# Order of the last two output products of the gated mixer in an eight-core decoder trunk, and the home of the last gated tile

### What is the reference?

```python
def spatial_gating_mixer(z, ln_g, ln_b, w_s, b_s):
    u, v = jnp.split(z, 2, axis=-1)
    v = layernorm(v, ln_g, ln_b)
    vc = v.reshape(bsz, s // 128, 128, 4, e // 4)
    w = w_s * mask                                   # (group, t, s), lower-triangular
    mixed = jnp.einsum('gts,bnsgd->bntgd', w, vc) + b_s.T[None, None, :, :, None]
    return u * mixed.reshape(bsz, s, e)

# layer 1; x is (8, 4096, 1024)
h = rmsnorm(x, norm_mix_g) * (1.0 + sc1) + sh1
z = gelu(h @ w_in1 + b_in1)                          # 1024 -> 2048, u and v
x = x + g1 * (spatial_gating_mixer(z, ...) @ w_out1)
h = rmsnorm(x, norm_ffn_g) * (1.0 + sc2) + sh2
x = x + g2 * (square(relu(h @ w_ff1)) @ w_ff2)
```

### What does the change do?

The output product of the next-to-last tile (ti = 6) gets a key 24 later than before, which places it behind the spatial products of the last tile. As the last tile's gating would then have to wait until that product has read ymix, it writes its products over uT, the factor that it reads; the last output product reads them there. All gating products of the last tile go to GpSimd; none goes to VectorE. The number and size of the operations stay as they were.

```diff
+                ym, yb = (uT, ub) if ti + 1 == ntiles else (ymix, ymb)
...
-                    two = ti + 1 == ntiles and ec % 2
-                    G.add("dve" if two else "pool", lambda e, ec=ec, q=q: e.tensor_tensor(
-                        out=ymix[:, ec, :], in0=t1[:, q, :], in1=uT[:, ec, :], op=ALU.mult), [t1b[q], ub[ec]], [ymb[ec]],
+                    two = False
+                    G.add("dve" if two else "pool", lambda e, ec=ec, q=q, ym=ym: e.tensor_tensor(
+                        out=ym[:, ec, :], in0=t1[:, q, :], in1=uT[:, ec, :], op=ALU.mult), [t1b[q], ub[ec]], [yb[ec]],
                           k, c_dve(512) if two else c_pool2(512))
                 for c in range(8):
-                    k = b + T1 + 6 + 1.75 * c
+                    k = b + T1 + (30 if ti + 2 == ntiles else 6) + 1.75 * c
                     B = bank("main")
                     wv, wb = wout[c // 4]
-                    pe([(lambda e, kk=kk, c=c, B=B, wv=wv: e.matmul(
-                        bk(B), wv[:, kk, (c % 4) * 128:(c % 4) * 128 + 128], ymix[:, kk, :], start=kk == 0,
-                        stop=kk == 7), [wb, ymb[kk]], c_mm(512)) for kk in range(8)], [B], k)
+                    pe([(lambda e, kk=kk, c=c, B=B, wv=wv, ym=ym: e.matmul(
+                        bk(B), wv[:, kk, (c % 4) * 128:(c % 4) * 128 + 128], ym[:, kk, :], start=kk == 0,
+                        stop=kk == 7), [wb, yb[kk]], c_mm(512)) for kk in range(8)], [B], k)
```

### What did one profiled run look like?

One profiled execution on the slowest core, in us unless ns is written; L12 is line 12 of the kernel. 1 busy time (PEld: TensorE's weight loads), 2 busy tenths in 40 slices (PEclk: granted clock), 3 DMA queues, 4 the chain that ended last, 5 costly groups with the idle time before them and its releaser, 6 DMA issues.

```text
span 2664.8 us, 53173 instructions; the slowest of 8 cores (2655.8 to 2664.8 us)
## 1 busy us (share of the span) xinstructions
PE 2563.7 (96%) x18204; PEld 1684.9 (63%) x18204; DVE 1872.8 (70%) x3391; ACT 1486.2 (56%) x2477; POOL 853.9 (32%) x952
## 2 busy tenths in 40 slices
PE   3999999999999999999999999998999999999998
PEld 1444454445666666788887444444766666788887
DVE  3577777777655666887887677776655656787887
ACT  4777777784545553343434676644545553545544
POOL 4555555542533440000002354412434440112111
PEclk9999999999999999999999999999999999999999
DMA  9844444449366348754538666553254336332431
GB/s 191 149 139 112 112 112 109 103 98 199 89 148 147 101 120 149 179 132 131 146 108 171 179 180 190 146 156 110 87 144 134 96 116 152 92 118 80 134 106 64
DMA packets 126426, 348.34 MB, mean 131 GB/s; under 512 B 13904, under 2 KB 16464, under 8 KB 115280
## 3 DMA queue, kind: packets, MB, share of 16 engines
q1 hardware_dynamic: 106464, 265.77, 32.9%
q0 software_dynamic: 19152, 78.65, 18.1%
q10 hardware_dynamic: 544, 0.52, 0.1%
HBM read 301.90 MB, written 117.44 MB: 157 GB/s over the span
## 4 chain that ended last, share of the span: by engine, by line
PE 79%; DMA 7%; POOL 4%; issue 3%; ACT 3%; DVE 3%; SPq 0%; DVEq 0%; ACTq 0%; POOLq 0%
PE ps L750 25%; PE ps L1328 14%; PE ps L1371 14%; PE ps L1233 10%; PE ps L1639 4%; PE ps L1584 3%; PE ps L1018 3%; POOL sb_arena L699 2%; DMA sb_arena<-xs 2%; PE ps L1193 2%; DMA xs<-sb_arena 2%; PE ps L991 2%; DMA sb_arena<-w_in 1%; DMA sb_arena<-x 1%; DMA sb_arena<-w_ff 1%
## 5 line engine op out<-in xcount | busy, mean ns | idle before, releaser
L750 PE MATMUL ps<-sb_arena 128*128 128x512 bf16 x4096 | 923.0, 381 | 6.5 <-DMA sb_arena<-w_in 6.5
L750 PEld LDWEIGHTS ps<-sb_arena 128*128 128x128 bf16 x4096 | 396.2, 98 | 463.8 <-issue 13.7
L699 POOL TENSOR_TENSOR sb_arena<-sb_arena 128x512 f32<-128x512 f32 (+1 forms) x259 | 357.1, 1379 | 795.9 <-ACT sb_arena L696 772.0
L1328 PE MATMUL ps<-sb_arena 128*128 128x256 bf16 x3584 | 402.9, 274 | 5.4 <-DVE sb_arena L1213 5.3
L1371 PE MATMUL ps<-sb_arena 128*128 128x256 bf16 x3584 | 398.6, 273 | 4.7 <-DVE sb_arena L1378 4.7
L1328 PEld LDWEIGHTS ps<-sb_arena 128*128 128x128 bf16 x3584 | 351.7, 98 | 57.3 <-issue 8.1
L1371 PEld LDWEIGHTS ps<-sb_arena 128*128 128x128 bf16 x3584 | 350.4, 98 | 46.8 <-issue 5.7
L1233 PE MATMUL ps<-sb_arena 128*128 128x256 bf16 x3136 | 351.9, 272 | 2.1 <-DVE sb_arena L1248 1.6
L1207 ACT ACTIVATE sb_arena<-ps 128x512 f32<-128x512 f32 x288 | 170.7, 594 | 292.8 <-PE ps L750 211.3
L1233 PEld LDWEIGHTS ps<-sb_arena 128*128 128x128 bf16 x3136 | 304.9, 98 | 43.3 <-issue 8.0
L1340 DVE SCALAR_TENSOR_TENSOR sb_arena<-ps,sb_arena 128x256 f32<-128x256 f32 x640 | 261.1, 474 | 87.3 <-PE ps L1328 86.2
(11 more groups left out here) (152 smaller groups left out, 3066.8 us busy)
## 6 DMA issues: line engine op xcount, KB each, us to landing
xs<-sb_arena SPq DMA_DIRECT2D x320, 256.0 KB, 4.5
sb_arena<-xs SPq DMA_DIRECT2D x160, 512.0 KB, 6.5
sb_arena<-w_ff POOLq DMA_DIRECT2D x32, 1024.0 KB, 12.9
sb_arena<-ada_w POOLq DMA_DIRECT2D x72, 256.0 KB, 4.9
sb_arena<-x SPq DMA_DIRECT2D x64, 256.0 KB, 3.9
hs<-sb_arena SPq DMA_DIRECT2D x16, 1024.0 KB, 12.8
sb_arena<-hs SPq DMA_DIRECT2D x16, 1024.0 KB, 5.2
sb_arena<-xs SPq DMA_DIRECT2D x64, 256.0 KB, 4.6
```

The lines of the kernel that those rows point to most:

```text
L699: G.add(adds, lambda e, c=c, to=to: e.tensor_tensor(out=to, in0=dst, in1=tmp[:, c % 2, :], op=ALU.add), [b_dst, tmpb[c % 2]], [b_to], key, ...
L750: parts = [(lambda e, kc=kc: e.matmul(bk(B), w[:, kc, col0:col0 + 128], hT[:, kc, :], start=kc == 0, stop=kc == 7), [wb, hb[kc]], c_mm(512 ...
L1328: parts.append((lambda e, m=m, fc=fc, h=h, r=r: e.matmul(bk(Bm)[:, h * H:(h + 1) * H], w[:, fc, m * 128:(m + 1) * 128], r, start=h == 0 an ...
```

### How fast was the old version?

| what | value |
|---|---|
| median of 3 runs | 2672.01 us (2668.89 to 2953.2) |
| profiled execution: own time, span of its slowest core | 2666.36 us, 2664.8 us |
| spans of the 8 cores | 2655.8 to 2664.8 us |
| TensorE busy | 2563.7 us, 96% of the span |
| VectorE, ScalarE, GpSimd busy | 70%, 56%, 32% |
| chain of waits that ended last | TensorE 79%, DMA 7%, GpSimd 4%, ScalarE 3%, VectorE 3% |

### What was expected?

TensorE was taken to bound the kernel where the change acts, except at the gated mixer's end, where the last output product waits for gating. 2672.0 - 12.7 gives 2659.3, or 2659 us, range 2652 to 2667.

### Did it help?

Run time stayed within half a per cent, down by 0.41%.

| | before | after |
|---|---|---|
| median | 2674.38 us | 2664.87 us |
| ratio, with its 95% interval | | 0.9959 (0.9942 to 0.9975) |
| profiled execution: own time, span of its slowest core | 2666.36 us, 2664.8 us | 2656.2 us, 2654.7 us |
| spans of the 8 cores | 2655.8 to 2664.8 us | 2640.6 to 2654.7 us |
| TensorE busy | 2563.7 us | 2563.2 us |

The change saves 0.41%, some 11 us (0.0041 x 2674). TensorE does the same work as before; most of what went is time in which it waited.

A forecast was written before the change was run, and what follows sets the result against it.

The forecast's parts named there:

- A change over 2%: Whole kernel: nearly excluded, since 12.7 us is half a per cent of the time whichever way it goes.
- The term of 12.7 us: End of the gated mixer: about 12.7 of the last output product's 26.5 us are a wait for gating, nearly all gained.
- That the moved product covers the gating: Last tile: eight GpSimd gatings, 9.3 to 13.4 us, should hide beside about 17 us of spatial and moved products.
- The feared late MLP input: MLP start, near 1818.3: if the input's steps stayed where they were (complete 1823.1), about 5 us lost, 8 kept.
- the way to a slower end: Crowded VectorE falls behind its list, delaying spatial products, gating and MLP input; two stalls of about 8 us give some 2675.

### Why was the prediction right?

The prediction of 2659 us, 2652 to 2667, held: 2664.87 us. It had taken 12.7 us from a median of 2672.0, a ratio of 0.9952; measured was 0.9959 (0.9942 to 0.9975). Of the 5.6 us by which the time lies above 2659.3, 2.4 are the base, whose median over more executions was 2674.38. A change over 2% was rightly called nearly excluded.

**The main cause.** The last tile's output product stood waiting for the eight products of spatial mixing with u ("gating"). TensorE takes its list in order, and nothing stood between the spatial products and this one to fill the time. The output product of the tile before, moved into that wait, filled it. From the spatial products of the next-to-last tile to the MLP's second matrix, the same matmuls took 101.1 to 102.6 us on the eight cores before (median 101.8) and 88.4 us on every core after. With the last gating left out and the old order kept, they took 88.4 us too (ratio of the whole time 0.9944, 0.9923 to 0.9964), so the wait was worth 13.4 us and nothing of it is left.

**The term of 12.7 us.** The prediction read it, on core 3, as 26.5 us of the last output product, less 13.8 us of work at TensorE's pace, and called all of it a wait. On core 3 the stretch just named was 101.1 us, the shortest of the eight, and 101.1 - 88.4 is 12.7 us; in the median of the cores the saving is 13.4. The idle time in the trace is only 9.2 us of it. About 1.3 us more is the lower clock in the first of the 57 matmuls that ran in a row behind the wait (13.6 us, where they take 12.3 at full pace), and some 2 us that seven matmuls ran alone, at 0.38 or 0.58 us each, where 0.216 is the pace in a row. The prediction had 15.3 us too for the work, by the pace of those 57, and chose 13.8 without a reason; the lower clock is the reason. Reading the cost as span less work at full pace caught all three; the sum of the idle times would have missed a quarter.

**Moving, not making faster.** The change also writes the last gating over u and gives all of it to GpSimd. With both, but the moved product back in its old place, the ratio was 0.9999 (0.998 to 1.0018). With the move and the writing over u, and the gating still alternating between GpSimd and VectorE, it was 0.9959 (0.994 to 0.9977), and the stretch 88.4 us. Writing over u is what lets gating and the moved product overlap: with the move alone, which differs from the kernel just told of only in that both products share one tile, GpSimd's first gating waited some 9.5 us until the moved product had read it, the stretch took 96.4 us, and 8.0 of the 13.4 us were lost again.

**That the moved product covers the gating** was right, but with less to spare than the prediction made of it. It allowed about 17 us of cover, the spatial and the moved products together, for 9.3 to 13.4 us of gating. On core 5 the two together took 15.6 us (1791.4 to 1807.0). Gating took 11.0 us, but began late: the first two groups of the moved product (3.5 us) ran before the first spatial product, at 1794.9, and the normalised v that this reads was complete only at 1794.0. Ahead of it VectorE's list had four sums of MLP weights, the last two of which waited for a transfer until 1788.3; without them it could have come at most 1.0 us earlier, as a result of ScalarE that it needs was ready only at 1789.7. The last gated block was ready 0.8 us before its matmul wanted it.

**The feared late MLP input.** The prediction allowed that the MLP's first normalised input, complete only at 1823.1 us before, might stay there, at a cost of 5 us of the gain. It did not: the input's norm matmul moved from 1803.1 to 1791.2 us with the rest, and the input was complete at 1814.2, 6.7 us before the MLP's first matmul. Nor did VectorE fall so far behind that TensorE had to wait, the way to a slower end; the v and u products ran back to back without idle time.

**What stays open.** The whole time fell by some 11 us, with 6.7 to 15.5 us as its interval; the 13.4 us of the stretch lie within it, and the runs do not tell whether the rest of the kernel gave any of it back.

### What carries over to other kernels?

Where a pipelined loop ends, look for the last iteration's chain of small steps with nothing behind it, and keep back an independent piece of the iteration before to put there. It must have the length of the chain (13.8 us of product for 11.0 us of gating here), and the two should share no buffer: without a second home for the gated tile, 60% of the gain in this stretch was lost. Price such a wait as the span less the work at its pace, not as the sum of the idle times.

### What did the runs show of the hardware?

The wait cost clock as well. Windows of core 3 before, over the wait of the last output product (length; busy us of PE, PEld, DVE, ACT and POOL with counts; then granted clock, DMA share, GB/s):

```profile
1806.00:1809.00 3.00, 0.75 (x2) 0.19 (x2) 3.00 (x4) 0.35 (x1) 1.29 (x1) 1.00 0.03 9
1809.00:1812.00 3.00, 1.14 (x2) 0.21 (x2) 3.00 (x5) 0.06 (x1) 1.47 (x1) 0.64 0.00 0
1812.00:1815.00 3.00, 0.69 (x3) 0.21 (x2) 3.00 (x4) 0.76 (x1) 1.47 (x1) 0.50 0.00 0
...
1818.00:1821.00 3.00, 3.00 (x10) 1.13 (x9) 2.38 (x5) 2.65 (x4) 0.00 (x0) 0.66 0.25 87
1821.00:1824.00 3.00, 3.00 (x15) 1.37 (x14) 2.62 (x4) 1.08 (x2) 0.00 (x0) 1.00 0.23 87
```

With lone matmuls and idle time, the granted clock fell from 1.00 to 0.50, which is 1.2 of 2.4 GHz, and it rose again while the 57 matmuls behind the wait ran in a row. TensorE's weight loads, one for each matmul, show the lower level:

```profile
1817.71 0.15 PEld L1639 LDWEIGHTS ps<-sb_arena 128*128 128x128 bf16 x1 [0.28 <-issue]
1818.14 0.15 PEld L1639 LDWEIGHTS ps<-sb_arena 128*128 128x128 bf16 x1 [0.28 <-issue]
```

They start every 0.43 us, where 128 matmuls of the same size behind them start every 27.63 / 128 = 0.216 us. The Trainium skill, "TensorE: Matmul & The Clock Gate", section "Wait — 56ns, not 53.3ns?", gives 426.7 ns and 215.7 ns from start to start for 512 columns at the two levels; the trace agrees. After the change the granted clock was 1.00 throughout this stretch (core 5, 1790 to 1830 us).

Before, it was VectorE's list that paced the alternating gating, not GpSimd: GpSimd idled 2.0 to 2.6 us between its gatings, while VectorE was busy without a pause with evictions, gating and preparations of the MLP, one of them lengthened from 1.22 to 2.17 us beside a gating on GpSimd:

```profile
1805.82 1.47 POOL L1632 TENSOR_TENSOR sb_arena<-sb_arena 128x512 bf16<-128x512 f32 x1 [2.55 <-DVE sb_arena L1626]
```
```profile
1806.20 2.17 DVE L1085 TENSOR_TENSOR sb_arena<-sb_arena 128x2048 bf16<-128x2048 bf16 x1
...
1823.27 1.22 DVE L1085 TENSOR_TENSOR sb_arena<-sb_arena 128x2048 bf16<-128x2048 bf16 x1
```

The Trainium skill, "SBUF — State Buffer", section "SBUF: two separate sides", says that a VectorE operation with two SBUF inputs and a GpSimd operation that reads SBUF lock each other out of a shared pair of ports. The trace fits that: the longer one ends 1.08 us after the gating did (1807.29), about its length alone. No run here isolates it.

ScalarE's list after the change has a new cost: two steps that need one table, Ln (L1602) and Exp (L1605), were separated by two gelus (L1616) that need another. This is ScalarE's timeline, core 5:

```profile
1784.03 1.28 ACT L412 ACT_TABLE_LOAD   x1 [0.49 <-DVE sb_arena L1600]
1785.33 0.30 ACT L1602 ACTIVATE sb_arena<-sb_arena 128x4 f32<-128x4 f32 x1
1785.64 1.28 ACT L412 ACT_TABLE_LOAD   x1
1786.94 1.27 ACT L1616 ACTIVATE sb_arena<-ps,sb_arena 128x512 bf16<-128x512 f32 x2
1788.22 1.28 ACT L412 ACT_TABLE_LOAD   x1
1789.52 0.20 ACT L1605 ACTIVATE sb_arena<-sb_arena 128x4 f32<-128x4 f32 x1
```

Exp came 1789.52 - 1785.64 = 3.9 us later than it could have, with two more table loads in the kernel (130, and 128 before). It ended at 1789.72, 1.0 us before VectorE, busy with sums of MLP weights until then, took up its result; so nothing waited for it.
